# A transformer block on 8 cores: four score banks, a ring of two PSUM banks, the modulation vectors shared between PE and DVE, and the first loads of stage 3 split

## The edit

Four parts. The scores rotate over four banks (0, 1, 2, 5) and the groups and extra items over two (6, 7). Of the four blocks of `w_ada` PE keeps two, and DVE multiplies and adds the other two over eight row blocks, for each of two vectors; PE then sums over the partitions with a column of ones. The context state of the backward direction gets its own place (in `kring`'s third block, not used until later) in place of `Sf`. The first loads of stage 3 are issued in parts, each behind the waits that it needs; `c2` is loaded twelve slots before the groups end, and the scores of a chunk wait for q and k alone. The order of the tiles in memory changes with it.

```diff
     def ring_bank(it):
-        return 5 + ring_at[it] % 3
+        return 6 + ring_at[it] % 2
+    def sbank(u):
+        return banks[(0, 1, 2, 5)[u % 4]]
+    Sbw = kring[:, 2, :, :].rearrange("p a n -> p (a n)").bitcast(F32)
...
     def pe1_free(w, it):
-        r = ring_at[it] - 3
+        r = ring_at[it] - 2
...
     def pe1_S(w, p):
-            if u >= 3:
-                if u - 3 in loc_nth:
-                    w.wait_ge(S1["v_T"], loc_nth[u - 3] + 1)
+            if u >= 4:
+                if u - 4 in loc_nth:
+                    w.wait_ge(S1["v_T"], loc_nth[u - 4] + 1)
...
     def pe0(w):
-        for j in range(4):
+        for j in (0, 2):
             w.wait_ge(wa_ld[j], 16)
...
+        for b, j in enumerate((1, 3)):
+            w.wait_ge(S0["ada_v"], 16 * (b + 1))
+            for cch in range(4):
+                for t in range(2):
+                    i = w.e.matmul(pcol[:, j * 4 + cch, t:t + 1], rtmp[:, b, t, cch * 128:(cch + 1) * 128], ones[:, 0:1],
+                                   start=True, stop=True)
+            i.then_inc(S0["ada_pe"].sem, 1)
+    def dve0_ada(w):
+        w.wait_ge(S0["c_silu"], 1)
+        n = 0
+        for b, j in enumerate((1, 3)):
+            w.wait_ge(wa_ld[j], 16)
+            for ko in range(8):
+                for t in range(2):
+                    acc = rtmp[:, b, t, :]
+                    if ko == 0:
+                        i = w.e.tensor_scalar(acc, wa[j][:, 0, :], sc[:, 0, t:t + 1], None, ALU.mult)
+                    else:
+                        w.wait_ge(S0["ada_v"], n - 1)
+                        i = w.e.scalar_tensor_tensor(acc, wa[j][:, ko, :], sc[:, ko, t:t + 1], acc, ALU.mult, ALU.add)
+                    i.then_inc(S0["ada_v"].sem, 1)
+                    n += 1
...
     def dve1_sf(w, i):
         if k in (0, 2):
-            if k == 2:
-                w.wait_ge(S1["s0_st"], 16)
-            w.e.tensor_copy(Sf[:, half * 512:(half + 1) * 512], pb[:, :]).then_inc(S1["v_sf"].sem, 1)
+            w.e.tensor_copy((Sbw if k == 0 else Sf)[:, half * 512:(half + 1) * 512], pb[:, :]).then_inc(S1["v_sf"].sem, 1)
...
+    def sp3_c2(w):
+        w.wait_ge(S1["g_mac"], 128)
+        w.wait_ge(S1["v_d"], 16)
...
+        w.e.dma_start(out=c2[:, :], in_=cst2_d[:, 0:768]).then_inc(S3["c2_ld"].sem, 16)
     def sp3_first(w):
...
-        end1_early(w)
-        sp3_ld(w, 0)
-        sp3_ld(w, 1)
+        for i_ in range(2):
+            w.wait_ge(kr_st[i_], 16 * 17)
+            w.wait_ge(qr_st[i_], 16 * 16)
+            w.wait_ge(krT_st[i_], 16 * 16)
+        sp3_qk(w, 0)
+        for i_ in range(2):
+            w.wait_ge(vr_st[i_], 16 * 17)
+        sp3_KV(w, 0)
+        w.wait_ge(S1["p_sf"], 70)
+        w.wait_ge(S1["sf_st"], 16 * 32)
+        sp3_sfi(w, 0)
...
     def pe3_sc(w, j):
         w.wait_ge(A_ld[j % 2], 32 * (j // 2 + 1))
-        w.wait_ge(B_ld[j % 2], 48 * (j // 2 + 1))
```

More of the change, by code:

```diff
@@ L276, in build @@
         hxi_all = T("hxi", [128, 2, 1024], BF16)
-        c2 = T("c2", [128, 768], F32)
         dmT = T("dmT", [128, 4, 128], F32)
@@ L280, in build @@
         V_all = T("V", [128, 2, 1024], BF16)
+        PTr_all = T("PTr", [128, 2, 512], BF16)
         K_all = T("K", [128, 2, 512], BF16)
@@ L286, in build @@
         qx_all = T("qx", [128, 2, 2, 512], BF16)
-        PTr_all = T("PTr", [128, 2, 512], BF16)
+        c2 = T("c2", [128, 768], F32)
         wo = T("wo", [128, 8, 1024], BF16)
@@ L333, in slots @@
         return [Ev(nc.alloc_semaphore("%s%d" % (name, i))) for i in range(n)]
-    S0 = sems("cst_ld mh_set one_set c_silu ident_bf ada_pe mod_add mod_ok")
+    S0 = sems("cst_ld mh_set one_set c_silu ident_bf ada_v ada_pe mod_add mod_ok")
     wa_ld = slots("wa_ld", 4)
@@ L361, in build @@
     B_ld = [xs_ld[i].after(16) for i in range(2)]
+    C_ld = slots("C_ld", 2)
     N_ld = [wr_ld[i].after(16 * (46 if i < 1 else 45)) for i in range(3)]
@@ L420, in pe0 @@
             i.then_inc(S0["ada_pe"].sem, 1)
+        w.wait_ge(S0["one_set"], 1)
+        for b, j in enumerate((1, 3)):
[20 more added lines that the diff above has]
+                    n += 1
     badac = C("bada").unsqueeze(2).broadcast_to([128, 48, 2])
@@ L426, in dve0 @@
         w.e.tensor_copy(identb[:, :], C("ident")).then_inc(S0["ident_bf"].sem, 1)
+        dve0_ada(w)
         w.wait_ge(S0["ada_pe"], 4)
@@ L649, in sp1_sf @@
             w.wait_ge(S1["v_sf"], 4)
-            w.e.dma_start(out=s0_d[:, :], in_=Sf[:, :]).then_inc(S1["s0_st"].sem, 16)
+            w.e.dma_start(out=s0_d[:, :], in_=Sbw).then_inc(S1["s0_st"].sem, 16)
         if k >= 3:
@@ L663, in sp1 @@
         for s in range(NSLOT + 4):
+            if s == NS - 12:
+                sp3_c2(w)
             if s == NS - 8:
@@ L722, in act1_P @@
                 w.wait_ge(S1["p_S"], u + 1)
-                src = banks[u % 3][:, :]
+                src = sbank(u)[:, :]
             w.e.activation(PT_all[:, u % 4, :], src, AF.Exp).then_inc(S1["a_P"].sem, 1)
@@ L892, in pe1_S @@
         for u in (2 * p, 2 * p + 1):
-            if u >= 3:
-                if u - 3 in loc_nth:
-                    w.wait_ge(S1["v_T"], loc_nth[u - 3] + 1)
+            if u >= 4:
+                if u - 4 in loc_nth:
+                    w.wait_ge(S1["v_T"], loc_nth[u - 4] + 1)
                 else:
-                    w.wait_ge(S1["a_P"], u - 2)
+                    w.wait_ge(S1["a_P"], u - 3)
         w.wait_ge(S1["v_ip"], v_nth[ip_at["k", kt // 4, 3]])
@@ L904, in pe1_S @@
             for g in range(2):
-                i = w.e.matmul(banks[(2 * p + g) % 3][:, hh * 128:(hh + 1) * 128], kk[g * 64:g * 64 + 64, :],
+                i = w.e.matmul(sbank(2 * p + g)[:, hh * 128:(hh + 1) * 128], kk[g * 64:g * 64 + 64, :],
                                qq[g * 64:g * 64 + 64, :], start=True, stop=True)
@@ L982, in dve1_evac @@
             else:
+                if n == 2:
+                    w.wait_ge(S1["s0_st"], 16)
                 w.e.tensor_copy(kring[:, n % 3, t, :], pb[:, :]).then_inc(S1["v_ip"].sem, 1)
@@ L1009, in dve1_T @@
             w.wait_ge(S1["p_S"], u + 1)
-            Sv = banks[u % 3][:, :].rearrange("p (h r q) -> p h r q", h=4, r=2)
+            Sv = sbank(u)[:, :].rearrange("p (h r q) -> p h r q", h=4, r=2)
             Tv = T_all[:, il % 3, :].rearrange("p (h r q) -> p h r q", h=4, r=2)
@@ L1043, in dve1_sf @@
         w.wait_ge(S1["a_sf"], k - 3)
-        gL = gLb if k < 2 else gLf
+        gL, St = (gLb, Sbw) if k < 2 else (gLf, Sf)
         for h in (2 * half, 2 * half + 1):
             sl = slice(h * 256, (h + 1) * 256)
-            j = w.e.scalar_tensor_tensor(Sf[:, sl], Sf[:, sl], gL[:, h:h + 1], pb[:, (h % 2) * 256:(h % 2 + 1) * 256],
+            j = w.e.scalar_tensor_tensor(St[:, sl], St[:, sl], gL[:, h:h + 1], pb[:, (h % 2) * 256:(h % 2 + 1) * 256],
                                          ALU.mult, ALU.add)
@@ L1202, in build @@
     cv_at = {34 + 7 * i: i for i in range(23)}
[L1204 to L1223, removed]
     def end1(w):
@@ L1285, in half_of, with sp3_qk, sp3_KV, sp3_sfi @@
         return slice(512, 1024) if kind[2] == "1" else slice(0, 512)
-    def sp3_ld(w, j):
+    def sp3_qk(w, j):
+        w.wait_ge(S3["g_qx"], j - 1)
+        w.wait_ge(S3["p_sc"], j - 1)
+        w.e.dma_start(out=qT_all[:, j % 2, :], in_=qr_d[31 - j, :, :]).then_inc(A_ld[j % 2].sem, 16)
+        w.e.dma_start(out=kT_all[:, j % 2, :], in_=krT_d[31 - j, :, :]).then_inc(A_ld[j % 2].sem, 16)
+    def sp3_KV(w, j):
         c0 = tok(j)
         w.wait_ge(S3["g_kz"], j - 1)
[L1291 to L1295, removed]
+        w.e.dma_start(out=K_all[:, j % 2, :], in_=kr_d[c0:c0 + 128, :]).then_inc(B_ld[j % 2].sem, 16)
         w.wait_ge(S3["p_out"], j - 1)
         w.e.dma_start(out=V_all[:, j % 2, :], in_=vr_d[c0:c0 + 128, :]).then_inc(B_ld[j % 2].sem, 16)
-        w.e.dma_start(out=sfi_all[:, j % 2, :], in_=sf_d[31 - j, :, :]).then_inc(B_ld[j % 2].sem, 16)
+    def sp3_sfi(w, j):
+        w.wait_ge(S3["p_out"], j - 1)
+        w.e.dma_start(out=sfi_all[:, j % 2, :], in_=sf_d[31 - j, :, :]).then_inc(C_ld[j % 2].sem, 16)
     def sp3_hxi(w, j):
@@ L1332, in sp3_hxi_first @@
         sp3_hxi(w, 1)
+    def sp3_c2(w):
+        w.wait_ge(S1["g_mac"], 128)
+        w.wait_ge(S1["v_d"], 16)
+        for i_ in range(2):
+            w.wait_ge(gb_st[i_], 16 * 4)
+        w.e.dma_start(out=c2[:, :], in_=cst2_d[:, 0:768]).then_inc(S3["c2_ld"].sem, 16)
     def sp3_first(w):
-        w.wait_ge(S1["v_ip"], len(v_nth))
-        w.e.dma_start(out=c2[:, :], in_=cst2_d[:, 0:768]).then_inc(S3["c2_ld"].sem, 16)
         w.wait_ge(S1["p_ip"], NS)
@@ L1340, in sp3_first @@
         w.e.dma_start(out=S_run[:, :], in_=s0_d[:, :]).then_inc(S3["s0_ld"].sem, 16)
-        end1_early(w)
-        sp3_ld(w, 0)
-        sp3_ld(w, 1)
+        w.wait_ge(S1["v_ip"], len(v_nth))
+        w.wait_ge(S1["g_qk"], 64)
+        w.wait_ge(S1["g_kzf"], 35)
+        w.wait_ge(S1["p_qt"], 32)
+        w.wait_ge(S1["a_qT"], 32)
+        for i_ in range(2):
```

(20 more changed lines are left out.)

## The computation

```python
# modulation vectors: one row for the latent tokens, one for the context
sh1, sc1, g1, sh2, sc2, g2 = split(silu(c) @ w_ada + b_ada, 6)
csh1, csc1, ...            = split(silu(c_ctx) @ w_ada + b_ada, 6)
hx = rmsnorm(x, norm1_g) * (1 + sc1) + sh1           # (4096, 1024)
hc = rmsnorm(ctx, norm1_g) * (1 + csc1) + csh1       # (256, 1024)
xq, xk, xv, xrq, xrk, xrv, xrg, xga, xgb = split(hx @ w_in)
# neighbourhood attention: 8 heads of 64, window 8 x 16, plus all context keys, one softmax
o_na = softmax(q @ [k_window, k_ctx].T + bias) @ [v_window, v_ctx]
# retention: 4 heads, dk 128, dv 256, chunks of 128, forward and backward
scores = (q @ k.T) * dmat
out    = scores @ v + (q @ state) * xi
state  = g_chunk * state + (k * zeta).T @ v
merged = sigmoid(xga) * (o_na @ w_proj_na) + sigmoid(xgb) * (o_ret @ w_proj_ret)
x = x + g1 * (merged @ w_out)
x = x + g2 * conv_ffn(modulate(rmsnorm(x, norm2_g), sh2, sc2))
y = rmsnorm(x, final_norm_g)
```

## Where the time went without the edit

| what | value |
|---|---|
| median of 3 runs | 2467.5 us |
| the profiled execution: its time, its span | 2458.98 us, 2457.4 us |
| spans of the eight cores | 2444.2 to 2457.4 us |
| PE busy | 2337.3 us (95%), 14996 matmuls |
| DVE, ACT, POOL busy | 1422.2 us (58%), 1231.5 us (50%), 1123.1 us (46%) |
| granted clock, 120 to 180 us, 180 to 240 us | 0.90, 0.87 |
| granted clock, 240 to 720 us | 1.00 |
| PE busy, 240 to 720 us | 453.5 of 480 us |
| DVE busy, 240 to 720 us | 338.9 of 480 us |
| PE busy and granted clock, 780 to 800 us | 11.33 of 20 us, 0.67 |
| L418 on PE (modulation vectors) | 54.7 us busy, from 16.3 to 71.2 us |
| L1013 on DVE (score + bias, one 128x512) | 686 ns |

### One profiled run, no edit

One profiled execution on the slowest core, in us unless ns is written; L12 is line 12 of the kernel. 1 busy time (PEld: TensorE's weight loads), 2 busy tenths in 40 slices (PEclk: granted clock), 3 DMA queues, 4 the chain that ended last, 5 costly groups with the idle time before them and its releaser, 6 DMA issues.

```text
span 2457.4 us, 48907 instructions; the slowest of 8 cores (2444.2 to 2457.4 us)
## 1 busy us (share of the span) xinstructions
PE 2337.3 (95%) x14996; PEld 1207.7 (49%) x14996; DVE 1422.2 (58%) x2850; ACT 1231.5 (50%) x1843; POOL 1123.1 (46%) x1704
## 2 busy tenths in 40 slices
PE   7878999999996999999999999999999999999998
PEld 7534555555553545555554554444444444444443
DVE  0355777677766455555545545877777445554452
ACT  2245767767676444544544544565556333432331
POOL 1154565555413454555555554644444333433333
PEclk9988999999998999999999999999999999999999
DMA  9956987666345433333333335994323222233122
GB/s 248 205 124 159 205 183 171 159 178 177 88 158 181 152 116 106 123 116 106 123 116 106 123 110 145 170 162 96 82 58 115 77 85 85 84 110 110 59 68 78
DMA packets 247172, 314.17 MB, mean 128 GB/s; under 512 B 51332, under 2 KB 189444, under 8 KB 246790
## 3 DMA queue, kind: packets, MB, share of 16 engines
q1 hardware_dynamic: 200806, 263.33, 34.9%
q0 software_dynamic: 46112, 47.71, 13.0%
HBM read 248.85 MB, written 115.61 MB: 148 GB/s over the span
## 4 chain that ended last, share of the span: by engine, by line
PE 84%; DVE 4%; DMA 4%; ACT 3%; issue 3%; POOL 1%; SPq 0%; DVEq 0%; ACTq 0%; POOLq 0%
PE psum_all L1959 23%; PE psum_all L1438 13%; PE psum_all L1987 13%; PE psum_all L835 9%; PE psum_all L1508 4%; PE psum_all L1489 4%; PE psum_all L831 4%; PE psum_all L905 2%; PE psum_all L418 2%; DMA t_h2b<-hx2T 2%; PE psum_all L922 2%; DMA sf<-t_Sfb 1%; ACT t_mT L1697 1%; DVE t_rtmp L992 1%; PE psum_all L1479 1%
## 5 line engine op out<-in xcount | busy, mean ns | idle before, releaser
L2008 ACT ACTIVATE t_ct<-psum_all,sb_cst 128x512 f32<-128x512 f32 x352 | 271.8, 777 | 221.8 <-PE psum_all L1959 221.0
L2060 DVE SCALAR_TENSOR_TENSOR t_ct<-psum_all,sb_cst,t_ct 128x512 f32<-128x512 f32 x352 | 260.5, 748 | 115.0 <-ACT t_ct L2008 114.9
L2142 POOL TENSOR_TENSOR t_hT<-t_ct 128x512 bf16<-128x512 f32 (+1 forms) x176 | 192.3, 1092 | 292.6 <-ACT t_ct L2014 291.6
L1959 PE MATMUL psum_all<-t_h2b,t_w 128*128 128x512 bf16 x1408 | 305.0, 379 | 2.3 <-DMA t_h2b<-hx2T 1.9
L1959 PE MATMUL psum_all<-t_h2b,t_wu 128*128 128x512 bf16 x1408 | 305.0, 379 | 0.0
L724 ACT ACTIVATE t_PT<-t_T 128x512 bf16<-128x512 f32 x312 | 188.3, 629 | 130.3 <-DVE t_T L1013 123.6
L2067 DVE SCALAR_TENSOR_TENSOR t_ct<-psum_all,sb_cst,t_ct 128x512 f32<-128x512 f32 x352 | 246.6, 743 | 0.0
L1013 DVE TENSOR_TENSOR t_T<-psum_all,t_btab 128x512 f32<-128x512 f32 x308 | 198.8, 686 | 69.0 <-PE psum_all L905 60.6
L1438 PE MATMUL psum_all<-t_w,t_hxi 128*128 128x512 bf16 x1024 | 236.8, 379 | 0.0
L1959 PEld LDWEIGHTS psum_all<-t_h2b,t_w 128*128 128x128 bf16 x1408 | 137.4, 98 | 168.4 <-issue 3.7
L1959 PEld LDWEIGHTS psum_all<-t_h2b,t_wu 128*128 128x128 bf16 x1408 | 137.8, 98 | 166.1
(11 more groups left out here) (180 smaller groups left out, 4023.5 us busy)
## 6 DMA issues: line engine op xcount, KB each, us to landing
t_wr<-w_ada SPq DMA_DIRECT2D x128, 128.0 KB, 4.0
t_xt<-x SPq DMA_DIRECT2D x32, 512.0 KB, 4.3
x<-t_x SPq DMA_DIRECT2D x32, 512.0 KB, 3.0
t_h2b<-hx2T SPq DMA_DIRECT2D x16, 1024.0 KB, 10.6
t_x1b<-x SPq DMA_DIRECT2D x32, 512.0 KB, 5.7
y<-t_x SPq DMA_DIRECT2D x31, 512.0 KB
t_regA<-x SPq DMA_DIRECT2D x28, 512.0 KB, 6.9
hT_lo<-t_hT SPq DMA_DIRECT2D x7, 1408.0 KB, 10.0
```

Of the source, the lines that this page charges most:

```text
L1959: i = w.e.matmul(banks[bk][:, 0:FB].rearrange("p (c n) -> p c n", c=4), wu[:, k, part * 1408 + fp * 128:part * 1408 + (fp + 1) * 128], h2b ...
L2008: w.e.activation(ct_all[:, F % 3, part, 0:FB], banks[UP_BANKS[u % 6]][:, 0:FB], AF.Identity, scale=cw[:, fch, 2:3], bias=cbias[:, fch:fch ...
L2060: w.e.scalar_tensor_tensor(ct[:, 1:FB + 1], pu[:, 0:FB], cw[:, fch, 1:2], ct[:, 1:FB + 1], ALU.mult, ALU.add).then_inc(S5["v_c1"].sem, 1)
L2142: w.e.tensor_tensor(hT_all[:, q % 2, fp, 0:n], ct_all[:, F % 3, 0, j0:FB + 2], ct_all[:, F % 3, 1, j0:FB + 2], ALU.mult).then_inc(S5["g_h" ...
```

## Measured

New time over old: 1.0238, so slower.

The changed kernel takes 2526.31 us (median of 4 runs, 2525.07 to 2527.41) against 2467.61 us before: a ratio of 1.0238, with a 95% interval of 1.0225 to 1.0251. It is slower by 58.7 us. The forecast had 2472 us, a loss of 5 us, with a chance of 0.49 for slower and 0.37 for faster; the time lies above its range of 2443 to 2502 us.

The account below looks back on a forecast made before the run. The prediction took PE, 95% busy, to set the time except at three places where it or its successors stand still. It summed 2467.5 - 32 + 37 = 2472.5 us and predicted 2472 us, range 2443 to 2502.

Parts of the forecast that it names:

- the three other parts: Start, state copy and first loads of stage 3, all outside the bank change: 16, 10 and 6 us, together 32 us less.
- The ring costs 52 us: Stage 1 groups and extra items in two banks: 36 us in some 45 slots, about 16 us more elsewhere.
- the forecast's mechanism: After rq and rk groups, bank evacuation takes 1.6 us against about 0.9 us of PE work: 0.7 to 0.9 us per slot.
- Four score banks save 15 us: Most of PE's 12.1 us wait for the bias addition and some of the wait for the exponentials go: 15 us together.
- The vectors 16 us sooner: At the start, with half the w_ada work on DVE, the vectors stand at about 55 us instead of 71.2: 16 us less.
- The state copy's stall, 10 us with its clock: The state copy no longer waits 8.3 us for a store, and the low clock behind it goes: 10 us less together.
- The first loads of stage 3, 6 us: At the start of stage 3 scores wait 8.7 us for an unread load; two loads instead of five give back about 6 us.
- The strongest way to the other side: Stalls fall in time PE would lose to DVE anyway; ring costs only 15 us more than score banks save: 2450 us.

## Afterwards

### Why the forecast had the direction and missed the size

The forecast added up 52 us of loss by the ring of two, 15 us of gain by the fourth score bank and 32 us of gain by the three other parts, 5 us of loss in all. Three steps of it failed: the ring cost 66 us, the fourth score bank gave nothing that can be told from noise, and the other parts gave 3 us. That the sign came out right is worth little, since the forecast gave "slower" 0.49.

**The main cause.** Taking one of the three PSUM banks over which projection groups and extra items rotate made stage 1 slower. With only this changed, the bank given to the scores, the kernel took 2534.4 us against 2470.4 us, 64 us more; with all but the banks changed, 2467.1 us, the same within its interval. The whole change measured 58.7 us. With the third bank taken away and left unused it was 66 us, so it is the shorter ring and not the use of the bank. With a ring of two, an item that stands between two groups makes the next group wait until the last group's bank has been read, and PE has less work between them than the reading takes: in the changed kernel PE waited 46.8 us for the two rope multiplications by which DVE reads the rq and rk groups, against 7.4 us before.

**The ring costs 52 us: right in kind, too small.** Shrinking the ring alone, with three score banks, cost 66 us. The forecast had 36 us for groups behind a state update, 45 stalls of 0.7 to 0.9 us. The trace of the changed kernel has 30 waits of groups for the rope multiplications with 26.3 us, 0.88 us each: the size of one was right, and their number was put too high. What was put too low is all other cases. The state update itself waits for the bank when a second item (a transposed x, q or k) precedes it, 19 times and 20.5 us; waits for a transposed x are 13.5 us (6.6 + 3.7 + 3.2, against 4.3 before); the forecast gave both together 16 us. Groups and updates wait 29.0 us for ACT's evacuations, in the five largest lines (11.3 + 7.0 + 3.8 + 3.7 + 3.2), of which 9.7 us are waits near stalls of ACT at a store, where PE lost 7.6 us before too; for the k groups state updates wait 7.3 us. To ACT and k the forecast gave nothing.

The waits add up to most of the loss. With the banks alone changed (core 5, against core 7 before), those for the rope multiplications grew by 39 us, for ACT's evacuations by 30, for x by 9 and for k by 7; gone are 21 us before the scores and 10 us before PV and the state update, the latter for GpSimd. That is 54 us net of the 64. Leaving out one of the two rope multiplications cut its waits from 46.0 to 16.4 us and the loss from 64 to about 43 us (one run on one side; from 67 to 48 us by the mean core), so the forecast's mechanism is shown for a quarter to a third of the loss; the rest is read from the waits alone.

**Four score banks save 15 us: wrong.** The ring of two with three score banks took 2536.4 us, with four 2534.4 us, a difference within the noise. The waits for the bias addition, 12.1 us before, fell to 1.6 us with three score banks as well; the reading is that PE, held by the ring, came to the scores later. Two measures against waits of one engine did not add here: the one that delayed the engine took the other's gain.

**The vectors 16 us sooner: true, and a loss of 6 us soon after.** The forecast had stage 0 shorter because DVE takes half of the work of PE. The sixteen DVE operations ran as forecast (10.2 us from 40.3 us on) and the first group started 17 us sooner. But the projection group that PE began at 115.74 us in the kernel before it began at 121.66 us in the kernel with all but the banks changed, 5.9 us later. The forecast did not ask what the groups need next. Seven blocks of projection weights were on their way in the kernel before until about 107 us (the last issued at 43.5 us, the longest landing 63.6 us), which then just sufficed. In the changed kernel PE waited 8.6 and 6.1 us for them (12.0 and 7.0 us with the old banks), and the 4.35 MB of the bias table, issued at 70.1 us instead of 86.2, shared the DMA engines with them: the last block took up to 74.6 us to land. With the table held back until the weights had landed, the weight waits went from 19.0 us to none and the last block landed at most 54.0 us after its issue, against 73.6 us; the kernel took 2464.9 and 2466.2 us against 2467.1 us, since PE then stood 20.0 us for small loads queued behind the table. The Trainium skill, page "DMA: Bandwidth & Descriptors", section "Issuing engines are not separate DMA queues", states that transfers started by different engines run on the same 16 DMA engines and interleave; the trace agrees, since the load on SyncE's queue delays one on GpSimd's by about 20 us (73.6 against 54.0 us to land).

**The state copy's stall, 10 us with its clock: about 7.** The 8.3 us wait of PE for a copy that stood behind a store disappeared. PE waited 3.0 us for GpSimd's preparation of a state update instead, and the stretch from that same group to the transposes near 145 us took 23.0 us without the bank change and 29.8 us before, 6.8 us less. That just pays for the 5.9 us lost at the start.

**The first loads of stage 3, 6 us: 3 to 4.** The forecast had the first scores wait for two loads instead of five. From the first group of stage 3 to the scores of its first chunk it took 12.2 us before, 8.3 us in the kernel without the bank change and 9.3 us in the changed one. Both old and new order issue these loads 8.6 to 9.6 us after the last stores of q and k were issued (775.55 and 785.11 us before, 780.20 and 788.76 us without the bank change), which the split cannot shorten; what held those stores was not looked into.

**The sum.** Forecast: 37 us of loss by the banks less 32 us of gains, 5 us. Measured with parts alone: 64 us less 3 us, 61 us, near the 58.7 us of the whole; the 3 us are near what the three places above give, 0.8 + 3.9 us. Half of the miss is the ring and the lost score gain (27 us), half the gains that did not arrive (29 us). The strongest way to the other side, stalls hidden in time lost to DVE anyway, did not occur: the ring cost 66 us and the fourth score bank gave nothing.

### What to carry to other kernels

Before a rotation of buffers is shortened, list the order of its users and ask for each pair of neighbours whether the work between them is longer than the reading of the first, with every engine that reads and every slot that holds two items; here PE, 95% busy, lost 64 us, mostly in gaps of about 1 us. The Trainium skill, page "Perfetto Trace Analysis", section "Matmuls", asks that independent groups rotate through different PSUM banks so that the evacuation of one overlaps the next; the traces agree, and add that small items between the groups use up the rotation as well. When a stage is to start earlier, look up when each of its inputs lands, not only the one that it waited for.

### What the runs showed of the hardware

- Eight 128x512 matmuls took 3.57 us instead of 1.89 just after PE had stood idle for 12.0 us, and the same after the waits of 8.6 us (changed kernel) and 8.3 us (kernel before). The mean granted clock of 60 to 120 us was 0.77 there against 0.97 in the kernel before. So each of these waits cost more than its own length: the matmuls after it ran at the lower of the two levels of the clock (1.2 instead of 2.4 GHz). The row is the window of 60 to 120 us of the kernel with all but the banks changed (busy us of PE, PEld, DVE, ACT and POOL, clock, DMA share, GB/s):

```profile
60.00:120.00 60.00, 38.11 (x184) 18.14 (x183) 14.00 (x42) 9.13 (x14) 1.49 (x4) 0.77 0.99 205
```
